# Key scaling in the block levels: after the mixed columns are copied, instead of after TensorE's level

## The edit

The key scalings of VectorE wait for ScalarE's copy of this level's k_mix (mix_cp) instead of for TensorE's matmuls of the level (lev_mm). The query scalings still wait for the matmuls. ScalarE's copy into k_mix for levels 2 to 7 gets a wait for the matmuls of the level before, which read k_mix. The last update, behind the mate scores, still waits for them with keys and queries.

```diff
-    def level_update(dve, h):
+    def level_update(dve, h, keys_free, queries_free):
 
         if h == 1:
+            queries_free()
             dve.tensor_tensor(Qb[:, :, :], Qf[:, :, :], Tx[:, 1, :].rearrange("p (a t) -> p a t", a=HEADS), ALU.mult)
...
         for x, side, d in ((Kf, 0, 0), (Kb, 1, 1), (Qf, 1, 0), (Qb, 0, 1)):
+            if x is Kf:
+                keys_free()
+            if x is Qf:
+                queries_free()
             part = halves(x, b)[:, :, side, :]
             mm = dve.tensor_tensor(part, part, t[:, d, :, 1 - side:2 - side].broadcast_to([P, n, b]), ALU.mult)
...
             act.wait_ge(lev_k.sem, lev_k.at(layer, lv - 1))
+            act.wait_ge(lev_mm.sem, lev_mm.at(layer, lv))
         i = 1 << (lv - 1)
...
         for lv in range(8):
-            dve.wait_ge(lev_mm.sem, lev_mm.at(l, lv + 1))
-            level_update(dve, 1 << lv)
+            level_update(dve, 1 << lv, lambda: dve.wait_ge(mix_cp.sem, mix_cp.at(l, lv)),
+                         lambda: dve.wait_ge(lev_mm.sem, lev_mm.at(l, lv + 1)))
             level_copy(dve, l, lv)
-        dve.wait_ge(lev_mm.sem, lev_mm.at(l, 9))
-        level_update(dve, 2 * P)
+        level_update(dve, 2 * P, lambda: dve.wait_ge(lev_mm.sem, lev_mm.at(l, 9)),
+                     lambda: dve.wait_ge(lev_mm.sem, lev_mm.at(l, 9)))
```

## The computation

```python
def chunk_scan(q, k, g, v):
    ...
    def step(state, inp):
        qc, kc, gc, vc = inp
        b = jnp.cumsum(gc, axis=2)
        inter = jnp.einsum('bhck,bhkv->bhcv', qc * jnp.exp(b), state)
        diff = b[:, :, :, None, :] - b[:, :, None, :, :]
        decay = jnp.exp(jnp.where(tril[:, :, None], diff, -jnp.inf))
        scores = jnp.einsum('bhtk,bhsk,bhtsk->bhts', qc, kc, decay)
        intra = jnp.einsum('bhts,bhsv->bhtv', scores, vc)
        ...

def hgrn2_bidirectional(h_q, h_ff, h_fb, h_i, h_g, lb_f, lb_b, norm_gain):
    ...
    out_f = chunk_scan(q, k_f, g_f, v)
    out_b = chunk_scan(q[:, ::-1], k_b[:, ::-1], g_b[:, ::-1], v[:, ::-1])[:, ::-1]
    o = rmsnorm(out_f + out_b, norm_gain.reshape(HG_HEADS, HG_V_DIM))
    ...
```

## Baseline

| | before |
|---|---|
| time, median (lowest to highest) | 2471.32 us (2469.88 to 2474.88) |
| the profiled execution's own time | 2470.11 us |
| its span | 2468.3 us |
| granted TensorE clock, mean | 0.979 |
| TensorE busy | 2372.0 us (96%) |
| VectorE busy | 1273.5 us (52%) |
| ScalarE busy | 824.0 us (33%) |
| GpSimd busy | 866.2 us (35%) |

### Its profile

How to read it: one execution, slowest core, us unless ns; L and a number is a source line. 1 busy time by engine, 2 the same in 40 slices (tenths; PEclk the granted TensorE clock), 3 DMA queues, 4 the chain that set the end, 5 groups by cost and what they waited for, 6 DMA issues and landing times.

```text
span 2468.3 us, 28041 instructions
## 1 busy us (share of the span) xinstructions
PE 2372.0 (96%) x11061; PEld 1909.6 (77%) x11061; DVE 1273.5 (52%) x1569; ACT 824.0 (33%) x935; POOL 866.2 (35%) x202
## 2 busy tenths in 40 slices
PE   6998999999998999989999999999999997999998
PEld 5887766888886888877758888888788765788887
DVE  6476344564436554763435643477655655640433
ACT  4233334332222242333343322222325532332322
POOL 3322122343443343321223444443432223244443
PEclk8999999999999999999999999999999998899999
DMA  5333132444445443331323444446773324244442
GB/s 124 86 71 66 35 69 52 86 103 101 88 100 124 125 102 86 69 68 35 68 52 84 98 91 102 98 102 146 143 149 67 69 59 95 53 101 91 97 107 72
DMA packets 192679, 218.02 MB, mean 88 GB/s; under 512 B 14528, under 2 KB 165192, under 8 KB 191816
## 3 DMA queue, kind: packets, MB, share of 16 engines
q1 hardware_dynamic: 192584, 216.68, 40.0%
HBM read 206.92 MB, written 9.73 MB: 88 GB/s over the span
## 4 chain that ended last, share of the span: by engine, by line
issue 58%; PE 26%; POOL 13%; DVE 3%; DVEq 1%; ACT 0%; POOLq 0%; ACTq 0%
POOL w_lo L2559 13%; PE psG L353 8%; PE psG L354 8%; PE psG L355 8%; PE psH L2017 1%; PE psH L2002 1%; PE psH L2030 0%; PE psH L1970 0%; DVE x2t L2516 0%; POOLq L2556 0%; DVE xT L2540 0%; DVE y L2536 0%; DVE sq L430 0%; DVEq L2538 0%; DVE sq_y L430 0%
## 5 line engine op out<-in xcount | busy, mean ns | idle before, releaser
L2559 POOL TENSOR_TENSOR w_lo<-raw,w_hi 128x2048 fp32r<-128x2048 f32 x186 | 859.4, 4621 | 1582.8 <-ACT w_hi L346 1582.8
L353 PE MATMUL psG<-h_hi,w_hi 128*128 128x512 f32 x1640 | 653.8, 399 | 17.3 <-DVE h_lo L474 13.2
L346 ACT CAST w_hi<-raw 128x2048 fp32r<-128x2048 f32 x186 | 354.9, 1908 | 880.6 <-PE psG L355 854.5
L354 PE MATMUL psG<-h_lo,w_hi 128*128 128x512 f32 x1640 | 643.4, 392 | 0.0
L355 PE MATMUL psG<-h_hi,w_lo 128*128 128x512 f32 x1640 | 643.3, 392 | 0.0
L353 PEld LDWEIGHTS psG<-h_hi,w_hi 128*128 128x128 f32 x1640 | 310.2, 189 | 122.9 <-issue 45.3
L355 PEld LDWEIGHTS psG<-h_hi,w_lo 128*128 128x128 f32 x1640 | 310.4, 189 | 66.4
L354 PEld LDWEIGHTS psG<-h_lo,w_hi 128*128 128x128 f32 x1640 | 310.8, 190 | 63.7 <-issue 1.4
L2484 DVE TENSOR_TENSOR hq<-r 128x512 f32<-128x512 f32 x32 | 84.9, 2692 | 155.0 <-ACT r L2261 155.0
L353 PE MATMUL psG<-hid_hi,w_hi 128*128 128x512 f32 x352 | 138.8, 394 | 6.2 <-POOL w_lo L2559 6.2
L354 PE MATMUL psG<-hid_lo,w_hi 128*128 128x512 f32 x352 | 137.7, 391 | 0.0
(11 more groups left out here) (434 smaller groups left out, 3345.5 us busy)
## 6 DMA issues: line engine op xcount, KB each, us to landing
raw<-in_w_in_dram SPq DMA_DIRECT2D x122, 512.0 KB, 6.3
raw<-in_w_gate_dram SPq DMA_DIRECT2D x44, 512.0 KB, 5.7
raw<-in_w_up_dram SPq DMA_DIRECT2D x44, 512.0 KB, 5.9
raw<-in_w_down_dram SPq DMA_DIRECT2D x32, 512.0 KB, 6.2
raw<-in_w_ff_in_dram SPq DMA_DIRECT2D x32, 512.0 KB, 6.1
raw<-in_w_ff_out_dram SPq DMA_DIRECT2D x32, 512.0 KB, 6.2
raw<-in_w_o_dram SPq DMA_DIRECT2D x16, 512.0 KB, 5.9
raw<-in_w_down_dram SPq DMA_DIRECT2D x16, 384.0 KB, 5.4
```

The lines of the kernel that those rows point to most:

```text
L346: act.copy(w_hi[:, s, :], raw[:, s, :]).then_inc(hi_done.sem, 1)
L353: pe.matmul(out, a_hi, b_hi, start=first, stop=False)
L354: pe.matmul(out, a_hi, b_lo, start=False, stop=False)
L2559: pool.tensor_tensor(w_lo[:, s, :], raw[:, s, :], w_hi[:, s, :].bitcast(F32), ALU.subtract)\
```

## Timing with the edit

The edit hardly moved the run time (-0.33%).

The change made the kernel faster: 2461.82 us median (2460.47 to 2464.25, 6 runs) against 2470.77 us (2469.56 to 2474.88, 6 runs) of the kernel before. The ratio is 0.9967, with a 95% interval of 0.9956 to 0.9978, so 8.2 us less, between 5.4 and 10.9 us. (The two medians lie 9.0 us apart.)

The account below looks back on a forecast made before the run. TensorE was taken to bound levels 0 to 7; shorter waits behind level 7 save 4.6 us (2466.7 us), a clock holding in both layers 6.0 more (2460.7 us). Likeliest was put at 2461.5 us, between 2458.5 and 2468.0 us.

Parts of the forecast that it names:

- Nothing from levels 0 to 7 themselves, as TensorE sets the time there: Through levels 0 to 7 TensorE, busy 14.00 of 14.00 us, covers VectorE's updates, so the change gives nothing there.
- Only two unhindered scalings leave the path, 2.3 us a layer: Behind level 7 the query scaling meets GpSimd's block instead; TensorE's wait falls from 4.8 to about 2.5 us a layer.
- The shift reaches the end: Nothing behind the wait before the mate matmuls has less slack than before, so 4.6 us for two layers remain: 2466.7 us.
- The clock: At the mate matmuls behind level 7, the clock likelier holds after a 2.5 us wait, in one or both layers: 3.0 us each.
- the case in which it falls at both: Clock holds behind level 7 in neither layer, so only the shorter waits count: 2466.7 us; no separate chance given.
- the pause that it took as harmless: Another stretch of the kernel before, with TensorE idle 1.26 of 2.00 us, where the clock stayed 1.00.

## Looking back

### Why the prediction came out close, and which step of it failed

**Main cause.** The gain comes from one place in each of the two layers: behind level 7, TensorE has only half a projection piece to do before the mate matmuls, and waited 4.82 us there until VectorE had updated keys and queries and copied the level's scores out of PSUM. The change puts the two key scalings into time in which VectorE had been idle. The wait falls to 2.55 us, in both layers. In the two profiled executions the mate matmuls behind it also run in 5.55 us instead of 6.75 us (layer 1: 5.55 instead of 6.63), since the clock of TensorE stays low for less long. Together these are 3.4 and 3.3 us in the two layers, 6.7 of the 7.5 us between the profiled spans. In the measured gain of 8.2 us the shorter waits are 4.5 us and a small term from the levels 0.9 us, which leaves 2.8 us for the clock. That share is an estimate from the two traces and the times: the interval of the gain (5.4 to 10.9 us) leaves 0 to 5.5 us for it, and the clock's price was seen to differ from execution to execution. With the keys early at level 7 alone the kernel took 2463.99 us (ratio to before 0.9975, interval 0.9965 to 0.9985); with the keys early at levels 1 to 6 only, 2468.88 us (0.9996, interval 0.9987 to 1.0005), which isn't told from no gain.

**Nothing from levels 0 to 7 themselves, as TensorE sets the time there: held but for a small term.** TensorE was busy for 107.86 of 108 us there before and for all 108.00 after. From the start of level 0's matmuls to the end of level 7's the change gave 0.46 us in each layer, 0.9 us in all, where the prediction had nothing. The kernel with keys early at levels 1 to 6 alone had 0.4 us of it. The rest of VectorE's saved time became idle time: in that kernel it was idle for 6.63 us before level 7's first scaling, instead of 4.36 us.

**Only two unhindered scalings leave the path, 2.3 us a layer: held.** The step was that GpSimd's subtraction blocks whichever scaling comes first behind level 7. After the change the query pair took 5.26 us. With the subtraction moved away from there it took 2.36 us, and in the kernel before, so moved, the key scaling took 1.23 us instead of 4.05 us. The wait of TensorE fell by 2.27 us. The Trainium skill, page "SBUF — State Buffer", section "SBUF: two separate sides", says that a VectorE operation with two SBUF inputs and a GpSimd operation that reads SBUF take the same port pair as an exclusive lock, so that the later one stands still. The trace agrees: VectorE's blocked operation ended 1.08 us after the subtraction did (212.76 against 207.10 + 4.58 = 211.68), about the 1.23 us that it needs by itself.

**The shift reaches the end: held.** Half a piece covers VectorE's last update, as before: TensorE's next pause behind the mate matmuls was 1.52 us in both kernels. Of the 7.5 us at the end, 6.7 us were saved behind level 7 of the two layers.

**The clock: this step failed.** The prediction said that with a wait of 2.5 us the clock would likelier hold, in both layers or in one, for 3.0 us a layer where it does, and put 2466.7 us on the case in which it falls at both. In the profiled execution it fell to 0.50 in both layers, and yet the time was not 2466.7 us. The step took the fall as all or nothing, with a fixed price of 3.0 us, and the pause that it took as harmless was 1.52 us long, well short of 2.5 us. Instead the low stretch was shorter, about 3.4 us instead of 6.8 us, and the saving 1.2 and 1.1 us in the two layers. The predicted 2461.5 us, next to the measured 2461.82 us, was a weighting of cases, of which the profiled execution showed none. Part of the saving in both layers, and the small term from the levels, happen to come to nearly the same sum. That the number is so close is partly luck: the prediction counted 9.8 us less than 2471.32 us, and the runs give 8.2 us (5.4 to 10.9).

**What the clock does behind the wait.** A wait's length does not fix the price. Behind 4.82 us the mate matmuls took 6.75 and 6.63 us in the two layers of one execution and 5.54 and 6.31 us in another; behind 2.55 us, 5.55 us three times and 3.91 us once; behind 2.0 us, 3.9 us; with no wait, 3.84 us. The fall doesn't come at a fixed point of the wait either. In stretches of 1 us the clock of the kernel before was down from 218 us on, during the wait. In the kernel after it was still 1.00 from 216 to 217, when TensorE was at work again, and 0.70 from 217 to 218. The price is what part of the low stretch falls on the mate matmuls. The Trainium skill, page "TensorE: Matmul & The Clock Gate", section "What's actually happening", says that the activity window runs freely and is not tied to the program, so that it matters where in it the work falls. The runs agree with that, but none moved the work by a known step to prove it. The load of raw weights that ran beside the wait doesn't decide it alone, as it was there in the one case of a 2.55 us wait in which the clock held; but both kernels with no fall in either layer had it elsewhere, and no run separates the two. Where the wait was gone, the times also lay close together (2453.02 to 2454.79 us, 4 runs), and where a wait of 2.0 us was left, they spread (2458.22 to 2466.72 us, 6 runs). These are few runs, so this is a hint.

**What the change left.** The block by GpSimd was worth as much as the change. Moving ScalarE's split behind the copy of the mate scores, with no other edit, gave 2462.20 us (ratio 0.9971, interval 0.9959 to 0.9983). Both together gave 2453.48 us (ratio 0.9934, interval 0.9919 to 0.9950).

### What to carry to other kernels

Before an update is taken out of a wait, find the one place where the cover of the bottleneck engine is shorter than the update; at all others nearly nothing is to be gained (0.4 us a layer from six levels here). When the first operation behind a wait is much longer than its twin (4.05 us against 1.23 us here), look for a GpSimd operation beside it and count only the unhindered length as saved; moving the GpSimd work to where nobody waits can be worth as much. Price a TensorE wait as its own length plus a clock term, and give that term a range rather than a yes or no (here 0 to 2.9 us on 3.84 us of matmuls).

### What the runs showed of the hardware that had not been expected

- Behind a wait of TensorE of only 2.55 us the clock still fell to 0.50, in both layers, and in the execution with level 7 alone, behind the same 2.5 us, in one layer of two. It fell after TensorE had waited for 2.55 us and then worked for 0.7 to 1.4 us more, and rose again while TensorE was busy without a pause.
- The time at the low clock came in unlike lengths: in layer 0, by the stretches, about 6.8 us in the kernel before (from 218 to past 224, with 0.79 in the last 2 us) and about 3.4 us after (0.85, 0.50 and 0.80 in three stretches of 2 us). Both lengths came behind the same wait of 4.82 us: with keys early at levels 1 to 6 only, 3.4 us in layer 0 and 6.8 us in layer 1.
- The block between VectorE and GpSimd seems to go both ways. In the kernel before with the subtraction moved, a subtraction that started at 224.03, while VectorE's last query scaling (1.2 us of a pair that ended at 224.98) was under way, took 5.35 us, where one that came first took 4.58 us. And the length of the blocked operation doesn't matter: a rope operation of about 0.2 us that started at 225.07, beside that subtraction, took 4.39 us.
